# Attention with stationary values: probabilities divided by GpSimd before the turn, outputs written feature-major

**Profiler page.** How to read it: one execution, slowest core, us unless ns; L and a number is a source line. 1 busy time by engine, 2 the same in 40 slices (tenths; PEclk the granted TensorE clock), 3 DMA queues, 4 the chain that set the end, 5 groups by cost and what they waited for, 6 DMA issues and landing times. The chain is left out here.

```text
span 3028.2 us, 56876 instructions
## 1 busy us (share of the span) xinstructions
PE 2885.4 (95%) x21248; PEld 2731.4 (90%) x21248; DVE 2349.6 (78%) x3880; ACT 1244.0 (41%) x2394; POOL 1174.5 (39%) x823
## 2 busy tenths in 40 slices
PE   6999989999999999999987899989989999899999
PEld 6999989999899999999874677789889999899999
DVE  8888897777749999999963566647468888977776
ACT  5444444444433333234444455522244444444343
POOL 4555545545443331223325000022355555444452
PEclk8999999999999999999997999999999999999999
DMA  4333322232322222231244777633533333223331
GB/s 157 92 92 100 96 84 88 87 92 84 115 57 86 85 85 72 83 86 51 86 157 126 265 259 251 216 133 131 156 107 91 105 96 94 77 91 108 102 92 60
DMA packets 363439, 340.35 MB, mean 112 GB/s; under 512 B 16895, under 2 KB 298082, under 8 KB 363166
## 3 DMA queue, kind: packets, MB, share of 16 engines
q1 hardware_dynamic: 358462, 330.41, 34.8%
q0 software_dynamic: 4128, 4.20, 0.5%
q10 hardware_dynamic: 576, 2.10, 0.2%
HBM read 299.60 MB, written 37.05 MB: 111 GB/s over the span
## 5 line engine op out<-in xcount | busy, mean ns | idle before, releaser
L294 PE MATMUL bank<-op_r_ffn,w_hi 128*128 128x256 f32 (+1 forms) x2992 | 583.0, 293 | 33.4 <-DVE op_r_ffn L275 16.4
L294 PEld LDWEIGHTS bank<-op_r_ffn,w_hi 128*128 128x128 f32 x2992 | 477.2, 191 | 40.5 <-issue 36.5
L294 PE MATMUL bank<-op_r_ffn,w_lo 128*128 128x256 f32 (+1 forms) x1496 | 434.6, 290 | 0.0
L294 PE MATMUL bank<-h_hi,w_hi 128*128 128x362 f32 (+1 forms) x1272 | 423.3, 333 | 6.2 <-ACT qi L2023 2.6
L435 POOL TENSOR_TENSOR w_lo<-sums_ffn,w_hi 128x512 fp32r<-128x512 f32 x214 | 317.5, 1493 | 266.4 <-ACT w_hi L431 266.4
L294 PE MATMUL bank<-h_lo,w_hi 128*128 128x362 f32 (+1 forms) x1272 | 419.0, 329 | 0.0
L294 PE MATMUL bank<-h_hi,w_lo 128*128 128x362 f32 (+1 forms) x1272 | 418.9, 329 | 0.0
L294 PE MATMUL bank<-op_r_ffn,more_hi_ffn 128*128 128x288 f32 (+1 forms) x1936 | 374.9, 291 | 14.1 <-ACT s_ffn L575 5.3
L294 PEld LDWEIGHTS bank<-op_r_ffn,more_hi_ffn 128*128 128x128 f32 x1936 | 306.5, 190 | 17.8 <-issue 8.5
L435 POOL TENSOR_TENSOR more_lo_ffn<-sums_ffn,more_hi_ffn 128x512 fp32r<-128x512 f32 x138 | 205.5, 1496 | 227.3 <-ACT more_hi_ffn L431 227.3
L294 PEld LDWEIGHTS bank<-op_r_ffn,w_lo 128*128 128x128 f32 x1496 | 287.0, 192 | 0.0
(11 more groups left out here) (431 smaller groups left out, 7244.0 us busy)
## 6 DMA issues: line engine op xcount, KB each, us to landing
raw<-in_w_ffn_in SPq DMA_DIRECT2D x132, 512.0 KB, 3.8
raw_ffn<-in_w_ffn_out SPq DMA_DIRECT2D x88, 512.0 KB, 3.5
v_ring<-in_cache_v SPq DMA_DIRECT2D x128, 256.0 KB, 4.6
raw<-in_w_in SPq DMA_DIRECT2D x53, 512.0 KB, 4.9
raw_ffn<-in_w_ffn_in SPq DMA_DIRECT2D x44, 512.0 KB, 3.7
kt_two<-in_cache_k SPq DMA_DIRECT2D x88, 256.0 KB, 3.5
kept_g<-stage SPq DMA_DIRECT2D x24, 544.0 KB, 3.1
gate<-kept_g SPq DMA_DIRECT2D x24, 544.0 KB, 3.6
```

What stands on the lines that cost most here:

```text
L294: mm = pe.matmul(out, left, right, start=(start and i == 0 and j == 0), stop=(stop and i == n - 1 and j == 2))
```

**Timings so far.**

- median of three runs: 3026.94 us (3022.72 to 3029.3)
- profiled execution, its own time: 3029.74 us
- span of its profile: 3028.2 us
- PE (TensorE matmul) busy: 2885.4 us, 95%
- DVE (VectorE) busy: 2349.6 us, 78%
- ACT (ScalarE) busy: 1244.0 us, 41%
- POOL (GpSimd) busy: 1174.5 us, 39%
- attention stage: about 1660 to 1990 us of the span

**Computes.**

```python
def sparse_core(q, k_sel, v_sel, valid):
    s = jnp.einsum("bthd,btkhd->bthk", q, k_sel, preferred_element_type=jnp.float32) * (DH_ATT ** -0.5)
    s = jnp.where(valid[:, :, None, :], s, -jnp.inf)
    p = jax.nn.softmax(s, axis=-1).astype(v_sel.dtype)
    o = jnp.einsum("bthk,btkhd->bthd", p, v_sel)
    return o.reshape(o.shape[0], o.shape[1], H_ATT * DH_ATT)
...
    m = sum_i sigmoid(gate_i) * (o_i @ w_o_i)   # o_att is one of three branches
```

**Patch.** For the att jobs only:

- VectorE's reciprocal is taken in a new plan entry "scale", one step after the job's scores, in place of with its product.
- GpSimd multiplies the whole probability row (`pb`, 128 partitions by 128 (i + 1) elements, in place) by that reciprocal; the turn waits for it instead of for the exponential.
- The values product has the 128x64 value block stationary and the 128 turned columns of `pt` moving, in the array columns 0 to 63 for even heads and 64 to 127 for odd ones. The number of matmuls is the same.
- VectorE copies the 64x128 product, unscaled, straight into `qT`. The 32 transposes from `o_sb` and their eight copies are gone, and so is `o_sb` (its place stays empty).
- The merge stage's splits also wait for the last of these copies.

```diff
-            if kind == "att" and i == 4 and h % 2 == 1:
-                add("oturn", s - 4, 0)
-                add("oturn", s - 4, 1)
             if kind == "mem" and i % 4 == 3:
                 add("oturn", s - 4, 0)
+        if 0 <= s - 1 < n:
+            add("scale", s - 1)
         if 0 <= s - 3 < n:
             add("values", s - 3)
...
         what, i, h = jobs[s]
         if what == "att":
-            return o_sb[:, i, h % 2 * DH:(h % 2 + 1) * DH]
+            return qT[h % 2 * DH:(h % 2 + 1) * DH, h // 2, i * P:(i + 1) * P]
         return o_m[:, i % 4, :]
+
+    def rescaled_by(s):
+
+        return sum(job_[0] == "att" for job_ in jobs[:s + 1])
...
+    def rescale(pool):
+        for entry, _ in plan:
+            s = entry[1]
+            if entry[0] != "scale" or jobs[s][0] != "att":
+                continue
+            pool.wait_ge(inverted, s + 1)
+            p = pb[:, s % 3, 0:(jobs[s][1] + 1) * P]
+            pool.tensor_scalar(p, p, rinv[:, s % 4:s % 4 + 1], None, ALU.mult).then_inc(rescaled, 1)
...
                 _, s, g, w = entry
-                pe.wait_ge(exped, s + 1)
+                if jobs[s][0] == "att":
+                    pe.wait_ge(rescaled, rescaled_by(s))
+                else:
+                    pe.wait_ge(exped, s + 1)
...
                 if what == "att":
+                    e = h % 2
                     for j in range(i + 1):
-                        mm = pe.matmul(bank[6][:, 0:DH], pt[:, j, :], vp[:, h // 2 % 2, j, h % 2 * DH:(h % 2 + 1) * DH],
-                                       start=(j == 0), stop=(j == i))
+                        mm = pe.matmul(bank[6][e * DH:(e + 1) * DH, 0:P], vp[:, h // 2 % 2, j, e * DH:(e + 1) * DH],
+                                       pt[:, j, :], start=(j == 0), stop=(j == i), tile_position=(0, e * DH))
...
             elif kind == "values":
                 what, i, h = jobs[s]
-                w = DH if what == "att" else P
-                dve.wait_ge(exped, s + 1)
-                dve.reciprocal(rinv[:, s % 4:s % 4 + 1], rsum[:, s % 4:s % 4 + 1]).then_inc(inverted, 1)
                 dve.wait_ge(valued, s + 1)
+                if what == "att":
+                    dve.tensor_copy(kept(s), bank[6][h % 2 * DH:(h % 2 + 1) * DH, 0:P]).then_inc(normed, 1)
+                    continue
                 dve.wait_ge(inverted, s + 1)
...
+            elif kind == "scale":
                 if s == 0:
                     after_heads(dve, "even_rows_stored")
                     after_heads(dve, "odd_rows_stored")
-                dve.tensor_scalar(kept(s), bank[6][:, 0:w], rinv[:, s % 4:s % 4 + 1], None, ALU.mult
-                                  ).then_inc(normed, 1)
+                dve.wait_ge(exped, s + 1)
+                if s >= 4 and jobs[s - 4][0] == "att":
+                    dve.wait_ge(rescaled, rescaled_by(s - 4))
+                dve.reciprocal(rinv[:, s % 4:s % 4 + 1], rsum[:, s % 4:s % 4 + 1]).then_inc(inverted, 1)
```

More of the change, by code:

```diff
@@ L2904, in attention @@
     qmbd = place("qmbd", [P, DEC_B, 4, 32], F32, 4096)
-    o_sb = place("o_sb", [P, 8, P], F32, 4096)
+    at += 4096
     o_m = place("o_m", [P, 4, P], F32, 2048)
@@ L2939, in attention @@
     root_negated = sem("root_negated")
+    rescaled = sem("rescaled")
     valued, normed = sem("valued"), sem("normed")
@@ L3005, in evict @@
             _, s, g = entry
-            what, i, h = jobs[s]
-            dst = qT[:, h // 2, g * 512:(g + 1) * 512] if what == "att" else qmT[:, h, (i - 3) * P:(i + 1) * P]
-            copy(dst, b).then_inc(evicted[me], 1)
+            _, i, h = jobs[s]
+            copy(qmT[:, h, (i - 3) * P:(i + 1) * P], b).then_inc(evicted[me], 1)
         elif kind == "pt":
@@ L3136, in on_pool @@
                              qmT[:, h, SEQ:NT].rearrange("p (b t) -> p b t", b=DEC_B)).then_inc(built, 1)
+        rescale(pool)
+    def rescale(pool):
[6 more added lines that the diff above has]
+            pool.tensor_scalar(p, p, rinv[:, s % 4:s % 4 + 1], None, ALU.mult).then_inc(rescaled, 1)
     def on_pe(pe):
@@ L3200, in on_pe @@
                 pe.wait_ge(normed, s + 1)
-                o = o_sb[:, 4 * entry[2]:4 * entry[2] + 4, :] if jobs[s][0] == "att" else o_m
                 for q in range(4):
-                    mm = pe.transpose(tb[:, q * P:(q + 1) * P], o[:, q, :], ident[:, :])
+                    mm = pe.transpose(tb[:, q * P:(q + 1) * P], o_m[:, q, :], ident[:, :])
                 mm.then_inc(turned, 1)
@@ L3407, in on_dve @@
                 what, i, h = jobs[s]
-                w = DH if what == "att" else P
-                dve.wait_ge(exped, s + 1)
-                dve.reciprocal(rinv[:, s % 4:s % 4 + 1], rsum[:, s % 4:s % 4 + 1]).then_inc(inverted, 1)
                 dve.wait_ge(valued, s + 1)
+                if what == "att":
+                    dve.tensor_copy(kept(s), bank[6][h % 2 * DH:(h % 2 + 1) * DH, 0:P]).then_inc(normed, 1)
+                    continue
                 dve.wait_ge(inverted, s + 1)
-                if what == "att" and h >= 2 and h % 2 == 0 and i == 0:
-                    dve.wait_ge(turned, turn_of[("oturn", last_of["att", h - 1], 1)] + 1)
                 if what == "mem" and i % 4 == 0 and s >= 12:
                     dve.wait_ge(turned, turn_of[("oturn", last_of["mem", s // 12 - 1], 0)] + 1)
+                dve.tensor_scalar(kept(s), bank[6][:, 0:P], rinv[:, s % 4:s % 4 + 1], None, ALU.mult
+                                  ).then_inc(normed, 1)
+            elif kind == "scale":
                 if s == 0:
@@ L3456, in attention @@
     tail.bind(dict(
-        keys_scored=(maxed, last_of["att", H - 1] + 1),
+        keys_scored=(maxed, last_of["att", H - 1] + 1), outputs_kept=(normed, last_of["att", H - 1] + 1),
         pages_used=(used5, use_of[("sc", DEC_B - 1, GROUPS)] + 1),
@@ L3667, in split @@
                 after_attention(act, "dve_evicted")
+                after_attention(act, "outputs_kept")
             else:
@@ L3759, in split @@
                 after_attention(dve, "turned")
+                after_attention(dve, "outputs_kept")
                 dve.wait_ge(o_low, 4)
```

**After the run.** Change in run time: +0.27%.

The changed kernel takes 3037.25 us (median of seven runs, 3034.03 to 3038.44), the kernel before, timed beside it, 3027.94 us (seven runs, 3022.72 to 3033.31). The ratio is 1.0027, 95% interval [1.0017, 1.0036]. The medians differ by 9.3 us and the ratio stands for 8.2: a small but clear loss. The profiled execution of after has a span of 3035.1 us.

A forecast was written before the change was run, and what follows sets the result against it. The prediction took TensorE to bound the attention stage, busy 302 of 330 us. Its terms, -5 - 2 + 8 + 3, made about 4 us more: 3031 us, with a range of 3018 to 3045 us.

The forecast's parts named there:

- the two costs: Attention stage: 8 us for changing the array's shape around the values product and 3 us for waiting on GpSimd's division.
- the change of the array's shape: Into and out of the 64-column values product in each of 64 jobs: estimated 8 to 10 us slower, 8 summed.
- a gap of 0.08 us: Where the array changes from 128*128 to a smaller shape, the next load starts 0.08 us late.
- GpSimd's division: Probabilities divided on GpSimd before the turn: 2.84 us for 1024 columns, making TensorE wait 3 us in all.
- the 1024-key job: Its division was to end after its turn's start, 0.3 to 0.5 us late for each head, 3 us in all.
- the 768-key job: Its division was to be late too, at no cost, since TensorE waits there for the sample softmax anyway.
- The transposes: Four groups of eight from the old output tile, removed: 4 to 5 us saved, 5 in the sum.
- doubling the moving columns: Values product, 128 columns moving for 64: no cost, perhaps up to 3 us back, 2 in the sum.
- the gains: Savings in the sum: 5 us from the removed transposes and 2 us from the values product's doubled moving columns.

**Why the prediction was right, and where its sizes were off.**

The forecast was 3031 us, slower by 4, with 3018 to 3045 as its range; the kernel took 3037.25 us against 3027.94, slower by 9.3. The direction and the two costs were right, and the sum came to less than half. The direction had some luck in it: the forecast gave slower a chance of 0.40 only, and its sum was a small remainder of larger terms with both signs.

**The main cause is the change of the array's shape.** The values product (probabilities times values, 64 groups of matmuls) now uses 64 of the array's 128 columns, while the scores before it and the turn behind it (the transposes of the next job's probabilities) use all 128. With only that undone (the 128x128 block with both heads' values stationary, half of the product copied) the kernel took 3025.46 us, 11.8 us less, though TensorE still waited 7.5 us for GpSimd. The forecast had 8 to 10 us, from a gap of 0.08 us read at the sample scores, once on the way in and once on the way out, and put 8 into the sum. This is the term that was most too small. The gaps are 0.093 and 0.091 us, close to what was read. Left out was that the second instruction behind each change is late as well, by 0.05 us each time, so a job loses 0.29 us and not 0.16. For 64 jobs that would be 17 us, with the little that the narrow product gains inside taken off; about a third of it lay in front of other waits or does not show for another reason. The Trainium skill says, in "TensorEngine Tiling (Array Packing)", Key Properties, that changing the tiling mode drains TensorE. The trace fits that, since the load behind each change no longer starts ahead of its matmul; it doesn't show the array running empty, and it adds the price that the page doesn't give.

**GpSimd's division: right in size by luck, wrong in place.** The forecast had 3 us from the 1024-key job, whose turn was to be 0.3 to 0.5 us late in each head. That turn does not wait in the changed kernel: the reciprocal starts at 1750.77, the division ends at 1753.87 and the turn starts at 1754.16, 3.4 us after the reciprocal. The forecast had compared a reciprocal that starts at 1868.56 (of an earlier job, in the place where the new one would stand) with a turn whose load starts at 1871.56 and whose first matmul at 1871.67, 3.1 us later. The measured division ends 3.1 us after its reciprocal starts, so by these rows the turn would have been about 0.1 us late at most, and with the product on the full array, where TensorE keeps its old pace, the spacing before it is 0.19 us in place of 0.11. The wait falls on the 768-key job, 1.3 us in four heads and 0.6 us in the other four, where the forecast had said that the wait for the sample softmax would pay for it. It does for the most part: 8.0 us of waits for GpSimd come, and without the division the wait for the softmax is back at 4.8 us. The net is 2.8 us (3034.41 us without the division), with intervals that overlap.

**The transposes: probably too large.** The forecast took 5 us for the transposes that fall away; without them the kernel before took 3024.96 us, 2.9 us less (interval 0.9 to 6.4 us). The forecast started from 1.06 us for a group of eight, but that row includes the tail of its last instruction: eight starts 0.109 us apart take 0.87 us of TensorE's path, 3.5 us for the four groups.

**The step that had no ground: doubling the moving columns.** The forecast said that this should cost nothing and might give back up to 3 us, of which 2 went into the sum, since 64-column instructions stood about as far apart as transposes of 128 columns. On the full array the later instructions stand 0.112 us apart with 64 and with 128 columns moving, so nothing comes back; the 0.109 us of the narrow product is part of the other shape. But the first spacing of a group was 0.056 us for most jobs, and with 128 columns moving on the full array it is 0.109 us. By these medians the doubling costs about 0.05 us in most of the 64 groups, some 3 us by this estimate, in place of a gain of 2. Whether it shows in the time stays open, as the next paragraph says.

The forecast's terms can be measured one behind the other: from the changed kernel, the division out gives 2.8 us, then the full shape 11.5 us, and what is left (3022.91 us) is 5.0 us below the kernel before: 2.8 + 11.5 - 5.0 = 9.3. The forecast had 3 + 8 - 7, so the shape was 3.5 us too small and the gains 2.0 us too large. Of the 5.0 us the transposes are 2.9. The other 2.1 us are a gain by the rest of the change (the exchanged operands, the output without a scaled copy), but only by the medians. In the profiled executions the attention stage takes 334.5 us in that kernel (1.5 us of it a single stall that no other run has) and 331.8 us in the kernel before without its transposes, so there the same rest costs 1.2 to 2.7 us. It lies within the scatter of the runs, and no run isolates it.

**What to carry to other kernels.**

A matmul that uses half of the array's columns is not free because its neighbours are short of work: count how often the array's shape changes in TensorE's order, at about 0.14 us each way here, and if nothing shares the other half, make the stationary operand full width, even with columns that no one reads. The 11.8 us came back by reading a wider slice of a tile that was in place, which made the whole change as fast as the kernel before (3025.46 us for 3027.9, interval of the ratio [0.9982, 1.0]), not clearly faster. An engine that was idle can take work on the way to the bottleneck only where the reader comes late enough; look for the job whose input is made last (here the 768-key row, whose reciprocal stands behind a 2.3 us reduction on VectorE and starts at 1767.28, 2.6 us ahead of the turn), not for the longest one.

**What the runs showed that was not expected.**

- After a change between 128*128 and 128*64 two things are late: the first instruction by 0.09 us, with its load starting together with it and not 0.11 us ahead, and the second by another 0.05 us.
- With 128*128 float32 weights, the spacing is 0.112 us whether 64 or 128 columns move; with 128*64 weights and 128 columns moving it is 0.109 us. Only the first spacing of a group follows the moving columns (0.056 and 0.109 us), where the first load starts 0.11 us or more ahead of its matmul. Where it is only 0.03 us ahead, as at the 384-key job in half of the heads, the first spacing is 0.13 and 0.18 us, and where load and matmul start together, as in the other half, 0.16 and 0.21 us, with no change of shape. So the second instruction is late wherever the first load has no lead; a change of shape makes that the rule.
- GpSimd multiplies one float32 input by a scalar for each partition in 2848 ns for 1024 columns and 605 ns for 128, which is 2.5 ns for each further column. VectorE makes a pass over 1024 columns that adds the mask and takes the maximum in 1284 ns. The Trainium skill, "GPSIMD Engine Reference", Engine selection, calls one-input work on GpSimd roughly line-rate. The trace doesn't bear that out for this operation, and the measurement decides.
